# The sync queue's expert weight loads are issued in another order, and eight transposes move ahead of two matmuls

**Profiler page.** The page is one execution under the profiler, slowest core; times in us unless marked ns, Lnnn a source line. Parts: engine busy times, 40 slices in busy tenths (PEclk is TensorE's granted clock), DMA queues, the critical chain, the costliest instruction groups (busy, mean ns, idle before and its releaser), DMA issues.

```text
span 469.4 us, 7275 instructions
## 1 busy us (share of the span) xinstructions
PE 437.4 (93%) x2614; PEld 215.3 (46%) x2614; DVE 213.8 (46%) x671; ACT 145.5 (31%) x336; POOL 149.6 (32%) x161
## 2 busy tenths in 40 slices
PE   5999999999999999999999999898999999969982
PEld 2554544445555556555455656573333333323220
DVE  2123555523675544646455575868742222221210
ACT  1221522234554556544334443533000000000000
POOL 1160588879169990000000011203431111100121
PEclk9999999999999999999999999999899999989997
DMA  8999993001600000019901017589899999999642
GB/s 322 376 426 349 403 405 143 1 0 54 243 0 1 1 1 2 0 45 416 407 28 46 2 53 262 200 321 373 299 335 381 405 393 373 377 400 354 222 70 38
DMA packets 27881, 100.09 MB, mean 213 GB/s; under 512 B 3392, under 2 KB 4928, under 8 KB 27456
## 3 DMA queue, kind: packets, MB, share of 16 engines
q1 hardware_dynamic: 22224, 86.74, 47.7%
q0 software_dynamic: 3888, 8.41, 7.5%
q10 hardware_dynamic: 1728, 4.40, 2.4%
HBM read 75.35 MB, written 29.97 MB: 224 GB/s over the span
## 4 chain that ended last, share of the span: by engine, by line
PE 74%; DMA 10%; DVE 8%; issue 3%; ACT 2%; POOL 1%; SPq 0%; POOLq 0%; DVEq 0%; ACTq 0%
PE bank L1475 22%; PE bank L1643 10%; PE bank L1822 9%; PE bank L1459 7%; DMA arena<-in_w_gu 6%; PE bank L1547 6%; PE bank L1565 6%; PE bank L1850 5%; PE bank L1510 4%; DMA arena<-slot_rows 2%; PE bank L1589 2%; PE bank L1653 1%; PE bank L1671 1%; DVE arena L1073 1%; DMA slot_rows<-arena,small 1%
## 5 line engine op out<-in xcount | busy, mean ns | idle before, releaser
L1475 PE MATMUL bank<-arena 128*128 128x512 f32 (+1 forms) x256 | 110.2, 580 | 5.8 <-DVE arena L1001 5.8
L1822 PE MATMUL bank<-arena 128*32 (+1 forms) x704 | 78.2, 594 | 1.1 <-DMA arena<-in_w_gu 1.0
L1475 PEld LDWEIGHTS bank<-arena 128*128 128x128 f32 x256 | 47.9, 193 | 53.3 <-issue 53.2
L1459 PEld LDWEIGHTS bank<-small,arena 128*128 128x128 f32 (+1 forms) x348 | 41.2, 138 | 35.2 <-issue 34.2
L1643 PE MATMUL bank<-arena 128*128 128x512 f32 x112 | 54.1, 605 | 0.6 <-issue 0.6
L1459 PE MATMUL bank<-small,arena 128*128 128x128 f32 (+1 forms) x348 | 49.2, 273 | 2.3 <-ACT arena L777 1.9
L709 POOL DMA_INDIRECT out<-arena x11 | 17.0, 1548 | 102.6 <-issue 59.1
L1850 PE MATMUL bank<-arena 128*32 128x512 f32 (+1 forms) x352 | 43.2, 636 | 3.6 <-DMA arena<-in_w_dn 2.5
L582 POOL TENSOR_SCALAR small<-small 128x1 f32<-128x1 f32 x16 | 3.6, 223 | 129.7 <-DVE small L1112 78.2
L1073 DVE COPY arena<-bank 128x512 f32<-128x512 f32 (+2 forms) x64 | 35.8, 581 | 19.3 <-PE bank L1459 19.3
L1822 PEld LDWEIGHTS bank<-arena 128*32 128x32 f32 x704 | 21.7, 110 | 48.4 <-issue 48.0
(11 more groups left out here) (206 smaller groups left out, 494.3 us busy)
## 6 DMA issues: line engine op xcount, KB each, us to landing
arena<-in_w_gu SPq DMA_DIRECT2D x16, 2048.0 KB, 20.7
arena<-in_w_dn SPq DMA_DIRECT2D x16, 1024.0 KB, 22.6
slot_rows<-arena SPq DMA_DIRECT2D x1, 13364.0 KB, 52.2
arena<-slot_rows ACTq DMA_DIRECT2D x8, 514.0 KB, 7.9
arena<-in_w_out SPq DMA_DIRECT2D x2, 2048.0 KB, 7.9
arena<-in_x_turned SPq DMA_DIRECT2D x4, 512.0 KB, 7.1
arena<-in_x SPq DMA_DIRECT2D x4, 512.0 KB, 13.0
arena<-in_w_in_k SPq DMA_DIRECT2D x1, 2048.0 KB, 14.4
```

What stands on the lines that cost most here:

```text
L1459: last = nc.tensor.transpose(TPB[p % 2][0:s.shape[-1], b * P:(b + 1) * P], s, ident)
L1475: last = nc.tensor.matmul(product_bank(i)[:, 0:width], hT[:, t, k, :], w[:, k, :], start=(k == 0), stop=(k == KD - 1))
L1822: last = nc.tensor.matmul(GU[g % 2][BLK * b:BLK * (b + 1), :], xT[g % 2][:, k, BLK * b:BLK * (b + 1)], w, start=(k == 0), stop=(k == KD - 1))
```

**Old kernel.**

| | before |
|---|---|
| median of 3 runs, us | 474.19 (471.1 to 474.58) |
| the profiled execution, us | 471.1, its span 469.4 |
| granted TensorE clock, mean share of full | 0.986 |
| PE busy | 437.4 us, 93% |
| DVE, ACT, POOL busy | 46%, 31%, 32% |
| DMA traffic | 100.09 MB, mean 213 GB/s |

**Computes.**

```python
def hier_moe(h, w_rg, b_rg, w_re, b_re, w_gate, w_up, w_down):
    ...                                   # top-1 of 4 groups, then top-2 of its 4 experts
    combine = jnp.sum(jax.nn.one_hot(eid, N_EXPERTS, dtype=jnp.float32) * wts[..., None], axis=-2)
    a = jnp.einsum('bsd,edf->bsef', h, w_gate)      # 16 experts, 1024 x 256 each
    u = jnp.einsum('bsd,edf->bsef', h, w_up)
    hid = jax.nn.silu(a) * u * combine[..., None].astype(h.dtype)
    return jnp.einsum('bsef,efd->bsd', hid, w_down)  # 16 experts, 256 x 1024 each

def reference(x, ...):
    ...
        x = x + mixed @ w_out[l]                     # attention
        h2 = rms_norm(x, g_ffn_norm[l])
        x = x + hier_moe(h2, ...)
```

**Change tried.** In the sync engine's order: `load_dn(4)` stands ahead of the load of item 0's rows, `load_dn(5)` ahead of the wait for the last dispatched rows, and the wait for the last attention maxima ahead of the rows of item 0. From expert 7 (gate and up) and expert 6 (down) on, the loads follow the items: for each item `g`, first the gate and up loads whose buffer `gate_up(g)` gives free, then the down loads whose buffer `down(g - 1)` gives free. The order was gu 11, 12, dn 10, 11, gu 13, 14, dn 12, 13, gu 15, dn 14, 15 and is now gu 11, 12, 13, 14, dn 10, 11, gu 15, dn 12, 13, 14, 15; what comes ahead of gu 11 is in the order of before. On PE the eight transposes of item 0's rows stand ahead of the last two matmuls of the output projection.

```diff
             sp.wait_ge(s_S, 2 * MU)
             load_dn(3, 3)
-
+            load_dn(4, 4)
+
+            sp.wait_ge(s_mx, 2 * MU)
             sp.wait_ge(s_disp[0], 16 * TOP * 2)
             sp.dma_start(xg[0], x_dram[0:P, :]).then_inc(s_xg[0], 16)
-            load_dn(4, 4)
-            sp.wait_ge(s_mx, 2 * MU)
             load_gu(4, 4)
             sp.wait_ge(s_y, len(groups))
             load_gu(5, 5)
             store(T - 1)
+            load_dn(5, 5)
             sp.wait_ge(s_disp[1], 16 * TOP * 2)
             for g in range(1, 3):
                 sp.dma_start(xg[g], x_dram[g * P:(g + 1) * P, :]).then_inc(s_xg[g], 16)
-            load_dn(5, 5)
...
             load_gu(6, 6)
-            def next_gu(n):
-                sp.wait_ge(s_gu, LAST_USE[held_before(gu_buffer, n)] + 1)
-                load_gu(n, n)
-
-            def next_dn(n):
-                sp.wait_ge(s_dn, 2 * (LAST_USE[held_before(dn_buffer, n)] + 1))
-                load_dn(n, n)
-
-            for n in range(7, 11):
-                next_gu(n)
-            for n in range(6, 10):
-                next_dn(n)
-            next_gu(11)
-            next_gu(12)
-            next_dn(10)
-            next_dn(11)
-            next_gu(13)
-            next_gu(14)
-            next_dn(12)
-            next_dn(13)
-            next_gu(15)
-            next_dn(14)
-            next_dn(15)
+            for g in range(ITEMS):
+                for n in range(RING_GU, E):
+                    if LAST_USE[held_before(gu_buffer, n)] == g:
+                        sp.wait_ge(s_gu, g + 1)
+                        load_gu(n, n)
+                for n in range(RING_DN, E):
+                    if LAST_USE[held_before(dn_buffer, n)] == g - 1:
+                        sp.wait_ge(s_dn, 2 * g)
+                        load_dn(n, n)
...
             side_turn(("ms", 1, T - 1))
-            last_projection(0, 3)
-            last_projection(1, 3)
             pe.wait_ge(s_xg[0], 16)
             pe.wait_ge(s_mx, 2 * MU)
             for b in range(2):
                 for i, v in enumerate(four(xg[0], b)):
                     last = nc.tensor.transpose(EB[b][:, i * P:(i + 1) * P], v, ident)
                 last.then_inc(s_et, 1)
+            last_projection(0, 3)
+            last_projection(1, 3)
             side_turn(("h2", T - 1, 0))
```

**After the run.** The kernel now needs 3.3% more time.

| | before | after |
|---|---|---|
| median, us | 474.38 (471.1 to 474.86, 4 runs) | 490.0 (488.21 to 490.71, 4 runs) |
| ratio to before | | 1.033, 95% interval 1.0279 to 1.0382 |
| the profiled execution, us | 471.1, span 469.4 | 488.91, span 487.2 |
| granted clock, mean | 0.986 | 0.969 |
| PE busy, us | 437.4 | 443.8 |

The change makes the kernel 15.6 us slower. Traffic is the same. The traced execution of before is the shortest of its runs, so the two traces lie 17.8 us apart, 2 us more than the medians.

The account below looks back on a forecast made before the run. In the experts PE and the DMA queue were both taken as near full, with PE waiting for weights where it waits. The terms 10.6 - 1.5 - 1.0 gave +8.1 us: 482 us predicted, range 476 to 487.

Parts of the forecast that it names:

- The swap: Sync queue's ring: gu 13 and 14 ahead of dn 10 take 10.6 us, so dn 10 lands at about 424.7, not 414.1.
- the wait of 1.03 us at `gate_up(8)` goes: PE at gate_up(8): gu 13 lands earlier, which removes the 1.03 us wait for a gate weight, but no more.
- the sum of 8.1 us: Whole change: 10.6 us of later dn 10, less 1.5 of backlog relief, less 1.0 of removed wait, gives +8.1 us.
- The early down load as a relief of 1.5 us: DMA queue, 324 to 330 us: dn 5, issued some 16 us earlier, takes at most 1.5 us off the backlog.
- The transposes delay routing by 0.9 us, which is hidden: PE ahead of the last projection: transposes delay the last tokens' routing about 0.9 us, hidden by PE's other work and backlog.
- The backlog hides a late front: DMA queue, over 20 us late: its backlog, with PE's other work, hides the about 0.9 us routing delay.
- The rival: Queue drains early, dn 10 lands by about 414, waits of 3.6 us go: 471 us; within 1% had chance 0.14.

**Why the prediction was wrong.**

The prediction was 482 us (476 to 487), slower; it is slower, at 490.0 us. The direction was right, and so was the mechanism of the ring, that is of the order in which the weights from expert 7 (gate and up) and 6 (down) on are loaded again. The size was not, because the front of the change, the two down loads moved ahead of routed rows and the transposes moved ahead of the last projection, was taken for harmless.

**The main cause, as measured.** Two delays of the same weight add up in the DMA queue. The down weight of expert 10, for which `down(6)`, item 6's product with the down weights, waits, now stands behind 4 MB of gate and up weights, which is 10.6 us at 395 GB/s. And routing is late: the sync engine issues in order, and it stood at its waits for the scattered rows (until 311.0 and 337.9 us, before 306.9 and 329.7) and for the last projection (the load behind that wait was out by 320.1 us in place of 312.9), so the DMA engines had too little to do: from 310 to 360 us they moved 286 GB/s in place of 355, which is another 8.7 us of transfers. Together 19.3 us; `down(6)` started at 433.24 us in place of 414.12, 19.1 us late. These are differences to the trace of before, a short execution of it; in the medians the change costs 15.6 us. The order of the ring alone cost 1.5% (481.7 us against a before of 474.9), the front without the ring's order 0.9% (478.8), both 3.3% (490.0).

**The swap: 10.6 us to the landing of the weight.** Right in the trace. With the ring's order alone the weight landed at 426.8 us; 424.7 was predicted, and 2.3 us of transfer time that this execution lost beforehand fit the rest. That the wait of 1.03 us at `gate_up(8)` goes came true as well. In the medians this order alone cost 6.8 us, where these two terms give 9.6; the trace of before, against which they were worked out, is 3.8 us shorter than the median of before in that comparison. That kernel's 481.7 us is the predicted 482 by luck: the sum of 8.1 us was for the whole change and had a relief in it that never came.

**The early down load as a relief of 1.5 us.** This is the step that failed, with the next two. It was read off a stretch, 324 to 330 us, in which a quarter of the DMA engines' time was free. With the queue's front changed alone no relief shows: from 310 to 360 us the engines moved 319 GB/s against 355, and `down(6)` waited until 417.7 us in place of 414.1. In the changed kernel the fifth down load went out at 321.4 us, 9 us earlier than before and not 16. And the term counted the fifth down load alone. The fourth, moved up in the same edit, now stands ahead of a small transfer that everything later hangs on, and the prediction gave it no price. With the fourth down load's 1 MB in flight, the first scatter of routed rows landed at 311.0 us in place of 306.9, and item 0's rows at 314.3. In place of a gain of 1.5 us the DMA engines lost 8.7. With this one load put back alone the changed kernel took 484.75 us, about 5 us less, and PE did not wait for item 0's rows.

**The transposes delay routing by 0.9 us, which is hidden.** Wrong with the down loads moved as well; without them it costs nothing, as predicted: PE's new order alone took 474.08 us, 0.9982 of before. The prediction took the moved transposes at their run time and did not ask when their input lands. Since it lands at 314.3 and PE comes at 311, the last projection stood behind an idle 3.3 us, and the granted clock fell to 0.50: the transposes took 1.97 us in place of 1.04, the projection 3.6 in place of 2.0. Routing of the last tokens started 6.3 us late. With the idle time filled with 32 useless transposes the granted clock stayed at 1.00 there and the kernel took 485.5 us in place of 490.0. So about half of the 8.3 us that the front costs on top of the ring (490.0 against 481.7) came back with PE kept busy; the trace of that kernel is of one of its longer executions (488.45 us), in which `down(6)` started only 1.4 us earlier than in the changed kernel, so where the whole of it lies was not seen.

**The backlog hides a late front.** Wrong. The prediction supposed that PE's lateness is absorbed by a queue that is behind. With the old order of the ring PE came to `down(6)` 14 us late, found its weight loaded and waited for no weight after it; that front cost 3.9 us in the median. With the new order the queue is what PE waits for, and the time that the queue idled in the front is paid again: the same front then costs 8.3 us (490.0 against 481.7).

**The rival.** That the queue would drain, the weight land by 414 us in spite of the swap, and the time be 471 us, did not come about: the weight landed at 433 us. The queue idled early and was full from 360 us on.

What stays open: item 3's rows were waited for 4.8 to 5.0 us in the changed kernel and in the ring's order alone, but 1.1 us before, though with the ring's order alone the program is that of before up to that point. The last scatter ahead of them took 8.7 us to land there and 4.6 before. Some of the 1.5% put down to the ring may be this; no run told it apart. Neither was it tried to keep the clock up at its second fall, or to put back the fifth down load alone. And how much of the 8.7 us of lost transfers an ordinary execution of before loses too is not known, since only a short one was traced.

**What to carry to other kernels.**

Order a full queue by when each transfer is needed, not by when its buffer comes free: a load that can go out earlier but is needed two items later pushes the one that is needed next. Keep bulk loads out from ahead of small transfers on which the next stage's release hangs, even where the DMA engines look partly free; here 1 MB, 2.7 us at 395 GB/s, cost about 5 us, as the queue behind the small transfer stood idle. And before work is moved ahead on an in-order engine, look up when its input lands, together with whatever else the change does to that input: here two edits that are each free (0.9982 and 1.0007 of before) cost 0.9% together.

**What was not expected of the hardware.**

After 3.33 us in which PE was idle the granted clock of the changed kernel was 0.50, and it stayed there from 314 to 320 us although PE was recorded busy all the time from 314.3 on. It was at 0.50 again from 324 to 330 us, and in the kernel with the idle time filled from 322 to 328 us, after a stretch in which PE was also recorded busy, with matmuls of only 16 and 20 columns and their weight loads. The first 24 matmuls of `gate_up(0)`, item 0's product with its gate and up weights, took 4.5 to 5.4 us in six of the eight kernels traced, and 2.78 in the kernel before and in that with the queue's front alone. One engine's useless work, 3.69 us of it, made the changed kernel 1% faster (485.5 us in place of 490.0).

One more megabyte in flight on the sync queue made a scatter issued by GpSimd land in 8.2 us in place of 4.5.
